# Memory values of a cross-attention block: four projection groups of 512 columns in place of eight of 256

## The chip, the cores and the metric

One Trainium2 chip, all 8 of its NeuronCores, one launch. Each core computes 128 of the 1024 rows of the output; the cores exchange nothing. The metric is the device time of the slowest core, in microseconds.

## The reference, cut to what matters

A decoder layer with a mixer, a cross-attention into 256 memory tokens and an MLP. The change touches `v`, the values of the cross-attention:

```
h = h + mixer(rms_norm(h)) 
mem_n = rms_norm(mem)                                  # (256, 1024)
q = (hn @ w_cq).reshape(b, s, 4, 256)                  # 4 heads of 256 columns
kv = (mem_n @ w_ckv).reshape(b, m, 2, 4, 256)
k, v = kv[:, :, 0], kv[:, :, 1]                        # v: (256 tokens, 4 heads x 256 columns)
p = softmax(einsum('bshd,bmhd->bhsm', q, k) / sqrt(256))
h = h + einsum('bhsm,bmhd->bshd', p, v) @ w_co
h = h + relu(rms_norm(h) @ w_ff1)**2 @ w_ff2
y = rms_norm(h)
```

## The kernel before, in words

Every engine has an order of work written out by hand; semaphores tie the engines together, and no planner is at work. Every engine takes its instructions strictly in that order.

**Split operands.** Matrices are multiplied as high and low parts in fp32r. A weight unit is 512 rows by 512 columns (1 MB). SyncE loads it into a raw place; ScalarE rounds it to the high part (`weight_hi`, L313); VectorE subtracts to get the low part (`weight_lo`, L349), in one, two or four pieces; TensorE waits for the piece (`wait_unit`) and then runs three matmuls for each 128 rows (`three`, L1125 high by high, L1126, L1127). Results of TensorE go through the same pair: ScalarE writes the high part from PSUM (`split_hi`, L313, or L314 with a scale), VectorE the low part (`split_lo`, L318, L319). A low part of a result counts up a semaphore that TensorE waits for where it reads the result or writes the PSUM bank again.

**Places.** There are eight places for units. SyncE issues the loads in the order of the units, each after the unit that held the place is used up (`freed`, and `w_used` counted by W_USED). Units 14, 17, 24 and 25 (`U_V2`) hold the weights of the memory values: 14 and 17 the columns of heads 0 and 1, 24 and 25 those of heads 2 and 3; 18 and 19 are the second half of the mixer's output product (`U_OUT_B`), 20 to 23 `U_CQ`, 26 to 29 `U_CO`, from 30 on the MLP.

**Memory values.** V2 is 256 tokens (two blocks `mb`) by 1024 columns. Group i of eight covers head h and token block mb (`h, mb = divmod(i, 2)`): eight steps k of three matmuls, with 128 columns of mem^T stationary and 256 columns of weights moving, so 24 matmuls. Then `mem_values_hi(i)` on ScalarE (L314) and `mem_values_lo(i)` on VectorE (L319), 128x256 each. The groups take banks 3, 2, 3, 2, 3, 6, 3, 3. Group i waits for the low part of the last group that had its bank (`kv2_lo`, `bank_before`), groups 1 and 5 for something else.

**Where the groups stand.** TensorE: groups 0 and 1 around the turn of the attention's output (`turn(O)`), ahead of the two products of U_OUT_B; group 2, then `turn_rows(r1, 1)`, then group 3, ahead of the four products of U_CQ; groups 4 to 7 between the softmax steps, in this order: `scores(0)`, `scores(1)`, first half of 4, `turn_q2(1)`, second half of 4, `turn_probs(0)`, 5, `turn_probs(1)`, `scores(2)`, `scores(3)`, 6, `cross_attend(0)`, `cross_attend(1)`, `turn_probs(2)`, `turn_cross(0)`, 7, `turn_probs(3)`, `cross_attend(2)`, `turn_cross(1)`, then the products of U_CO (L1464 on), with `cross_attend(3)`, `turn_cross(2)` and `turn_cross(3)` inside. `turn_*` are transposes on TensorE (L1131). `cross_attend(h)` multiplies the probabilities of head h by its values.

ScalarE in the same stage, in order: `exponentials(0)`, `cross_q_hi(1)`, `exponentials(1)`, `mem_values_hi(4)`, `probs_hi(0)`, `weights_hi(U_CO)`, `mem_values_hi(5)`, `probs_hi(1)`, `exponentials(2)`, `exponentials(3)`, `mem_values_hi(6)`, `cross_out(0)`, `cross_out(1)`, `probs_hi(2)`, `cross_out_hi(0)`, `weights_hi(U_CO + 1)`, `mem_values_hi(7)`, `probs_hi(3)`, `cross_out(2)`, `cross_out_hi(1)`, `weights_hi(U_CO + 2)`, `cross_out(3)`, `cross_out_hi(2)`, `weights_hi(U_CO + 3)`. VectorE has the low parts in the same order: `probs_lo(0)`, `weights_lo(U_CO)`, `mem_values_lo(5)`, `probs_lo(1)`, `maxima(2)` and so on.

Of the kernel before, what the change touches and what calls it, by code (L numbers as in the profile page):

```python
# [34 lines left out]
MB = N_MEM // P  # L35
# [12 lines left out]
U_V2 = (14, 17, 24, 25)  # L48
# [53 lines left out]

MEM_BANK = (3, 3, 3, 3, 4, 6, 7, 6) + (3, 2, 3, 2, 3, 6, 3, 3)


def bank_before(n):

    return max((m + 1 for m in range(n) if MEM_BANK[m] == MEM_BANK[n]), default=KC)  # L110

# [13 lines left out]
def build(nc, first, x_later, x_rows, x_own, mem_t, mem_rows, weights, small, w_spatial, v_gain, final_gain, y):  # L125
# [104 lines left out]
    SSM, RSM = stat(MB), stat(MB)  # L230
# [67 lines left out]
    def tok(n, width=P):  # L298
        return slice(n * width, (n + 1) * width)
# [56 lines left out]
    def freed(u):  # L356

        if u in W_USED:
            return w_used, used_count(u)
        if u >= U_FF + 2:  # L360
            for g in range(FG):
                if u == ff1_unit(g, 1):
                    return ff1_done, g + 1
                if u == ff2_unit(g, 1):
                    return ff2_used, g + 1
        return {U_K + 1: (k_done, HEADS), U_Q + 1: (group_done, group_count("Q")), U_U + 1: (group_done, group_count("U")),
                U_V + 1: (group_done, group_count("V7")), U_K2 + 1: (kv2_done, 4), U_K2 + 3: (kv2_done, KC),
                U_OUT_B: (r1.done, 1), U_OUT_B + 1: (r1.done, 2), U_CQ + 2: (q2_done, 1), U_CQ + 3: (q2_done, 2),
                U_V2[1]: (kv2_done, KC + 4), U_V2[3]: (kv2_done, 2 * KC), U_CO + 2: (r2.done, 1), U_CO + 3: (r2.done, 2)}[u]

    block = nc.Block()
    with block:
# [126 lines left out]
        def _(act):  # L499
# [174 lines left out]
            weights_hi(act, U_V2[1])  # L674

            def mem_values_hi(i):
                h, mb = divmod(i, MB)
                act.wait_ge(kv2_done, KC + i + 1)
                split_hi(V2[:, 0, mb, tok(h, QUART)], PS[:, MEM_BANK[KC + i], quarts[0]], RSM[:, mb:mb + 1]).then_inc(kv2_hi, 1)

            weights_hi(act, U_OUT_B)
            mem_values_hi(0)
            merged_hi(2)
            weight_hi(act, U_OUT_B + 1, 0)
            mem_values_hi(1)
# [13 lines left out]

            rows_hi(r1, 0, H1_T, G_CROSS)  # L700
            weights_hi(act, U_CQ)
            mem_values_hi(2)
            rows_hi(r1, 1, H1_T, G_CROSS)
            weights_hi(act, U_CQ + 1)
            rows_square(r1, 0, 0)
            rows_square(r1, 0, 1)
            mem_values_hi(3)
            weights_hi(act, U_CQ + 2, U_CQ + 3)

            def cross_q(c):  # L710
# [34 lines left out]
            exponentials(0)  # L745
            cross_q_hi(1)
            exponentials(1)
            mem_values_hi(4)
            probs_hi(0)
            weights_hi(act, U_CO)  # L750
            mem_values_hi(5)
            probs_hi(1)
            exponentials(2)
            exponentials(3)
            mem_values_hi(6)
            cross_out(0)
            cross_out(1)
            probs_hi(2)
            cross_out_hi(0)
            weights_hi(act, U_CO + 1)  # L760
            mem_values_hi(7)
            probs_hi(3)
            cross_out(2)
            cross_out_hi(1)
# [53 lines left out]
        def _(dve):  # L818
# [124 lines left out]
                last.then_inc(mt_lo, 1)  # L943

            def mem_values_lo(i):
                h, mb = divmod(i, MB)
                dve.wait_ge(kv2_hi, KC + i + 1)
                split_lo(V2[:, 1, mb, tok(h, QUART)], PS[:, MEM_BANK[KC + i], quarts[0]], V2[:, 0, mb, tok(h, QUART)], RSM[:, mb:mb + 1]).then_inc(kv2_lo, 1)

            for h in range(HEADS):  # L950
                if h < 4:
# [44 lines left out]
            weights_lo(dve, U_V2[1])  # L996
            group_scale(O[:, quarts[1]], RO[:, 4:8], 4, RSTD_O1, o_scaled)
            weights_lo(dve, U_OUT_B)
            mem_values_lo(0)
            merged_lo(2)  # L1000
            weight_lo(dve, U_OUT_B + 1, 0)
            mem_values_lo(1)
            weight_lo(dve, U_OUT_B + 1, 1)

            def add_rows(r, c, bank):
# [12 lines left out]
            weight_lo(dve, U_CQ, 0)  # L1018
            add_rows(r1, 1, 5)
            weight_lo(dve, U_CQ, 1)  # L1020
            mem_values_lo(2)
            rows_lo(r1, 1, H1_T, G_CROSS)
            weights_lo(dve, U_CQ + 1)
            mem_values_lo(3)
            weights_lo(dve, U_CQ + 2, U_CQ + 3)

            def cross_q_lo(c):
# [44 lines left out]
            mem_values_lo(6)  # L1072
            probs_lo(2)
            cross_out_lo(0)
            weights_lo(dve, U_CO + 1)
            mem_values_lo(7)
            probs_lo(3)
            cross_out_lo(1)
            weights_lo(dve, U_CO + 2)
# [41 lines left out]
        def _(pe):  # L1121
            mm = nc.tensor.matmul

            def three(out, s_hi, s_lo, m_hi, m_lo, first, last):
                mm(out, s_hi, m_hi, start=first, stop=False)  # L1125
                mm(out, s_hi, m_lo, start=False, stop=False)  # L1126
                return mm(out, s_lo, m_hi, start=False, stop=last)  # L1127
# [230 lines left out]

            def mem_values(i, ks=range(KC)):

                h, mb = divmod(i, MB)
                if ks[0] == 0:

                    if i == 0:
                        pe.wait_ge(mt_lo, 2)
                    elif i == 1:
                        pe.wait_ge(o_done, 2)
                    elif i == 5:
                        pe.wait_ge(q2_scaled, 1)
                    else:  # L1370
                        pe.wait_ge(kv2_lo, bank_before(KC + i))
                for k in ks:
                    u = U_V2[2 * (h // 2) + k // 4]
                    wait_unit(u, k % 4)
                    cols = quarts[h % 2]
                    last = three(PS[:, MEM_BANK[KC + i], quarts[0]], MEM_HI[:, k, tok(mb)], MEM_LO[:, k, tok(mb)],
                                 W_HI[PLACE[u]][:, k % 4, cols], W_LO[PLACE[u]][:, k % 4, cols], k == 0, k == KC - 1)
                    if i % 4 == 3 and k == 3:
# [4 lines left out]
            rows_product(merged, merged_ready, 4, U_OUT_A, lo_half).then_inc(w_used, 1)  # L1383
            rows_product(merged, merged_ready, 5, U_OUT_A + 1, lo_half).then_inc(w_used, 1)
            mem_values(0, lo_half)
            mem_values(1, lo_half)
            mem_values(0, hi_half)
            pe.wait_ge(o_scaled, 2)
            turn(lambda k: O[:, tok(k)], 0, (2, 3), (2, 3)).then_inc(mt_turned, 1)
            mem_values(1, hi_half)  # L1390
            rows_product(merged, merged_ready, 4, U_OUT_B, hi_half).then_inc(r1.done, 1)
            rows_product(merged, merged_ready, 5, U_OUT_B + 1, hi_half, lambda: turn_rows(r1, 0)).then_inc(r1.done, 1)
            mem_values(2)
            turn_rows(r1, 1)
# [28 lines left out]
            def turn_probs(h):  # L1423
                pe.wait_ge(s_exp, h + 1)
                if h:
                    pe.wait_ge(pt_lo, h)
                else:
                    pe.wait_ge(kv2_lo, KC + 4)
                turn(lambda mb: E[:, h, tok(mb)], 2, range(MB), range(MB)).then_inc(pt_turned, 1)

            def cross_attend(h):
                pe.wait_ge(pt_lo, h + 1)

                pe.wait_ge(kv2_lo, KC + (MB * h + MB if h else 6))
                if h == 1:
                    pe.wait_ge(q2_scaled, 2)
                elif h >= 2:
                    pe.wait_ge(xv_scaled, h - 1)
                for mb in range(MB):
                    last = three(PS[:, cross_bank(h), quarts[0]], P_T[h % 2][:, 0, tok(mb)], P_T[h % 2][:, 1, tok(mb)],  # L1440
                                 V2[:, 0, mb, tok(h, QUART)], V2[:, 1, mb, tok(h, QUART)], mb == 0, mb == MB - 1)
                last.then_inc(xv_done, 1)

            def turn_cross(h):
                pe.wait_ge(xv_scaled, h + 1)
                if h >= 2:
# [12 lines left out]
            scores(3)
            mem_values(6)  # L1460
            cross_attend(0)
            cross_attend(1)
            turn_probs(2)
            turn_cross(0)  # L1464
            mem_values(7)
            turn_probs(3)
            cross_attend(2)
            turn_cross(1)

            def out_ready(k):  # L1470
                return o2_lo, 1 + k // 2
# [115 lines left out]
```

## Time and profile before

| what | us |
|---|---|
| median of 2 runs (349.38 to 349.76) | 349.57 |
| the profiled execution, its own time | 349.91 |
| its span on the slowest core, core 2 | 347.5 |
| spans of the eight cores | 340.4 to 347.5 |
| granted TensorE clock, mean of a core | 0.983 (core 2) to 0.998 (core 0) |

The span is the time from a core's first to its last instruction; some 2.4 us of the profiled execution lie around it. Times in rows are microseconds from the start of the span of the core named. A matmul's record is longer than the step to the next one, since matmuls overlap: the pace is read from starts.

### The profile page before, as it was taken

The page shows a single profiled execution, that of the slowest core. Times are in us where ns is not written, and L with a number is a line of the kernel's source. Part 1 is how long each engine was busy: PE and PEld are TensorE (multiplying, and loading weights), DVE is VectorE, ACT ScalarE, POOL GpSimd, SP SyncE. Part 2 cuts the span into 40 slices and gives each one's busy share as a digit, 9 for nine tenths or more (in the row PEclk, how much of TensorE's full clock was granted, in tenths as well). Part 3 has the DMA queues.
Part 4 walks back from the last instruction along what each step waited for, and adds up shares of the span by engine and source line. Part 5 has one row for each costly group of instructions (what it writes and reads, how often), then busy time and mean ns, then how long its engine had stood idle before and what let it go on. Part 6 is the DMA issues. An engine that isn't in the chain of part 4 may idle for free.

```text
span 347.5 us, 4542 instructions; the slowest of 8 cores (340.4 to 347.5 us)
## 1 busy us (share of the span) xinstructions
PE 330.7 (95%) x1774; PEld 284.1 (82%) x1774; DVE 254.8 (73%) x289; ACT 235.8 (68%) x324; POOL 33.3 (10%) x40
## 2 busy tenths in 40 slices
PE   6999999998899999989999999999979999999992
PEld 5888888887688899979988888997758888888881
DVE  1774207996937888798757888869849977897863
ACT  4777824848747858495527498687879887778542
POOL 1000020000000552335010010000120000000001
PEclk9999999999999999996999999999998999999998
DMA  7999806308474130553059859759999999999701
GB/s 179 336 303 342 293 6 238 111 10 247 154 267 181 60 121 2 215 181 151 1 193 355 279 180 323 292 178 316 304 361 354 346 330 350 343 347 354 302 0 60
DMA packets 12404, 77.90 MB, mean 224 GB/s; under 512 B 1504, under 2 KB 1504, under 8 KB 3936
## 3 DMA queue, kind: packets, MB, share of 16 engines
q1 hardware_dynamic: 12240, 77.60, 65.0%
q8 instruction: 14, 0.23, 0.3%
q10 hardware_dynamic: 144, 0.02, 0.1%
q14 instruction: 6, 0.05, 0.0%
HBM read 77.09 MB, written 0.52 MB: 223 GB/s over the span
## 4 chain that ended last, share of the span: by engine, by line
PE 72%; DVE 14%; DMA 6%; ACT 4%; issue 2%; POOLq 0%; POOL 0%; DVEq 0%; ACTq 0%
PE ps L1125 21%; PE ps L1127 20%; PE ps L1126 20%; DVE w_lo L349 6%; DMA w_raw<-weights 4%; PE ps L1131 4%; DVE keys_T L318 3%; PE ps L1261 3%; DVE keys_scaled L847 1%; DMA gains_and_bias<-small 1%; ACT w_hi L313 1%; PE ps L1201 1%; DVE q_T_lo L318 1%; PE ps L1202 1%; DVE a_T L318 1%
## 5 line engine op out<-in xcount | busy, mean ns | idle before, releaser
L349 DVE TENSOR_TENSOR w_lo<-w_raw,w_hi 128x1024 fp32r<-128x1024 f32 (+1 forms) x88 | 135.3, 1575 | 30.2 <-ACT w_hi L313 30.1
L313 ACT ACTIVATE w_hi<-w_raw 128x1024 fp32r<-128x1024 f32 (+1 forms) x88 | 112.6, 1330 | 12.9 <-DMA w_raw<-weights 12.8
L1125 PE MATMUL ps<-w_hi,h_T 128*128 128x512 f32 x80 | 32.8, 411 | 2.6 <-DVE w_lo L349 2.2
L1125 PE MATMUL ps<-w_hi,xT_hi 128*128 128x512 f32 x80 | 31.6, 395 | 1.2 <-DVE w_lo L349 1.2
L1127 PE MATMUL ps<-w_hi,h_T 128*128 128x512 f32 x80 | 32.0, 400 | 0.0
L1126 PE MATMUL ps<-w_lo,h_T 128*128 128x512 f32 x80 | 31.8, 398 | 0.0
L1127 PE MATMUL ps<-w_hi,xT_lo 128*128 128x512 f32 x80 | 31.2, 390 | 0.0
L1126 PE MATMUL ps<-w_lo,xT_hi 128*128 128x512 f32 x80 | 31.2, 390 | 0.0
L1125 PE MATMUL ps<-w_hi,ff_hidden_T 128*128 128x512 f32 x64 | 25.0, 390 | 0.0
L1127 PE MATMUL ps<-w_hi,ff_hidden_T 128*128 128x512 f32 x64 | 24.9, 389 | 0.0
L1126 PE MATMUL ps<-w_lo,ff_hidden_T 128*128 128x512 f32 x64 | 24.9, 389 | 0.0
L1127 PE MATMUL ps<-xT_hi,w_lo 128*128 128x512 f32 x60 | 23.4, 389 | 0.0
L1126 PE MATMUL ps<-xT_lo,w_hi 128*128 128x512 f32 x60 | 23.4, 389 | 0.0
L1125 PE MATMUL ps<-xT_hi,w_hi 128*128 128x512 f32 x60 | 23.3, 389 | 0.0
L1125 PE MATMUL ps<-memT_hi,w_hi 128*128 128x256 f32 x64 | 19.3, 302 | 1.9 <-DVE w_lo L349 1.9
L1125 PEld LDWEIGHTS ps<-w_hi,h_T 128*128 128x128 f32 x80 | 15.5, 193 | 6.4 <-issue 2.6
L313 ACT ACTIVATE keys_T<-keys_scaled 64x512 fp32r<-64x512 f32 x16 | 10.1, 630 | 15.0 <-DVE keys_scaled L847 14.9
L893 DVE TENSOR_TENSOR_SCAN one_minus_beta<-one_minus_beta 128x1024 f32<-128x1024 f32 x8 | 18.2, 2282 | 2.4 <-ACT one_minus_beta L585 2.2
L469 POOL TENSOR_TENSOR beta<-beta,one_minus_beta 128x1023 f32<-128x1023 f32 x8 | 16.5, 2066 | 24.3 <-DVE one_minus_beta L893 24.3
L1125 PEld LDWEIGHTS ps<-w_hi,xT_hi 128*128 128x128 f32 x80 | 15.0, 188 | 4.6 <-issue 1.6
L1126 PE MATMUL ps<-memT_lo,w_hi 128*128 128x256 f32 x64 | 18.5, 290 | 0.0
L1125 PE MATMUL ps<-w_hi,memT_hi 128*128 128x256 f32 x64 | 18.5, 289 | 0.0
(212 smaller groups left out, 728.5 us busy)
## 6 DMA issues: line engine op xcount, KB each, us to landing
w_raw<-weights SPq DMA_DIRECT2D x58, 1024.0 KB, 9.7
x_rows<-x_rows SPq DMA_DIRECT2D x4, 1024.0 KB, 20.2
x_and_key_weights<-first SPq DMA_DIRECT2D x7, 512.0 KB, 10.9
x_later<-x_later SPq DMA_DIRECT2D x4, 512.0 KB, 16.0
w_raw_A<-weights SPq DMA_DIRECT2D x1, 1024.0 KB, 6.0
w_raw_B<-weights SPq DMA_DIRECT2D x1, 1024.0 KB, 10.0
memT<-mem_t SPq DMA_DIRECT2D x1, 1024.0 KB, 5.9
mem_rows<-mem_rows SPq DMA_DIRECT2D x1, 1024.0 KB, 5.9
```

Source lines behind the costliest of these rows:

```text
L313: return nc.scalar.activation(out, src, ACT.Copy)
L318: return nc.vector.tensor_tensor(out, src, f32(hi), ALU.subtract)
L349: dve.tensor_tensor(piece(W_LO, u, j), raw_piece(u, j), f32(piece(W_HI, u, j)), ALU.subtract).then_inc(w_lo, 1)
L469: pool.tensor_tensor(BETA[h % 3][:, 0:SEQ - 1], BETA[h % 3][:, 0:SEQ - 1], M[h % 2][:, 1:SEQ], ALU.mult).then_inc(weighed, 1)
L847: nc.vector.tensor_tensor(KS[:, i % 2, :], PS[:, i, :] if half else K_RAW[:, i, :], R[:, halves[half]], ALU.mult).then_inc(k_scaled, 1)
L893: nc.vector.tensor_tensor_scan(m, m, m, 1.0, ALU.mult, ALU.bypass).then_inc(scanned, 1)
L1125: mm(out, s_hi, m_hi, start=first, stop=False)
L1126: mm(out, s_hi, m_lo, start=False, stop=False)
L1127: return mm(out, s_lo, m_hi, start=False, stop=last)
L1131: last = nc.tensor.transpose(PS[:, bank, tok(q)], chunk(k), ident[:, :])
L1201: mm(out, Q_HI[:, odd, f, :], KT[:, f, odd, halves[half]], start=True, stop=False)
L1261: last = mm(PS[:, 2, tok(h % 4)], A_T[h % 2][:, part, tok(tb)], V[:, tb, h, :], start=tb == 0 and part == 0, stop=tb == TB - 1 and part == 1)
```

## The change

The eight groups become four of 512 columns: group i covers two heads c and one token block (`c, mb = divmod(i, 2)`), so a group fills a whole PSUM bank and is still 24 matmuls. There are four evictions on ScalarE and four on VectorE, 128x512 each. The banks are 3, 2, 3, 3. The places in the three written orders are new, and so are the counts that others wait for.

```diff
-MEM_BANK = (3, 3, 3, 3, 4, 6, 7, 6) + (3, 2, 3, 2, 3, 6, 3, 3)
+MEM_BANK = (3, 3, 3, 3, 4, 6, 7, 6) + (3, 2, 3, 3)
...
-                U_V2[1]: (kv2_done, KC + 4), U_V2[3]: (kv2_done, 2 * KC), 
+                U_V2[1]: (kv2_done, KC + 2), U_V2[3]: (kv2_done, KC + 4), 
...
@@ ScalarE; VectorE has the same moves, with mem_values_lo and weights_lo
             weights_hi(act, U_OUT_B)
-            mem_values_hi(0)
             merged_hi(2)
             weight_hi(act, U_OUT_B + 1, 0)
-            mem_values_hi(1)
+            mem_values_hi(0)
             weight_hi(act, U_OUT_B + 1, 1)
...
             weights_hi(act, U_CQ)
-            mem_values_hi(2)
             rows_hi(r1, 1, H1_T, G_CROSS)
...
-            mem_values_hi(3)
+            mem_values_hi(1)
             weights_hi(act, U_CQ + 2, U_CQ + 3)
...
             exponentials(1)
-            mem_values_hi(4)
             probs_hi(0)
             weights_hi(act, U_CO)
-            mem_values_hi(5)
+            mem_values_hi(2)
             probs_hi(1)
             exponentials(2)
             exponentials(3)
-            mem_values_hi(6)
             cross_out(0)
...
             weights_hi(act, U_CO + 1)
-            mem_values_hi(7)
+            mem_values_hi(3)
             probs_hi(3)
...
@@ TensorE
             def mem_values(i, ks=range(KC)):
-                h, mb = divmod(i, MB)
+                c, mb = divmod(i, MB)
                 if ks[0] == 0:
                     if i == 0:
                         pe.wait_ge(mt_lo, 2)
                     elif i == 1:
                         pe.wait_ge(o_done, 2)
-                    elif i == 5:
-                        pe.wait_ge(q2_scaled, 1)
                     else:
-                        pe.wait_ge(kv2_lo, bank_before(KC + i))
+                        pe.wait_ge(kv2_lo, KC + (1, 3)[i - 2])
...
             mem_values(0, lo_half)
-            mem_values(1, lo_half)
-            mem_values(0, hi_half)
+            mem_values(0, range(4, 6))
             pe.wait_ge(o_scaled, 2)
             turn(lambda k: O[:, tok(k)], 0, (2, 3), (2, 3)).then_inc(mt_turned, 1)
-            mem_values(1, hi_half)
+            mem_values(0, range(6, KC))
             rows_product(merged, merged_ready, 4, U_OUT_B, hi_half).then_inc(r1.done, 1)
             rows_product(merged, merged_ready, 5, U_OUT_B + 1, hi_half, lambda: turn_rows(r1, 0)).then_inc(r1.done, 1)
-            mem_values(2)
+            mem_values(1, lo_half)
             turn_rows(r1, 1)
-            mem_values(3)
+            mem_values(1, hi_half)
...
-                    pe.wait_ge(kv2_lo, KC + 4)
+                    pe.wait_ge(kv2_lo, KC + 2)
...
             def cross_attend(h):
                 pe.wait_ge(pt_lo, h + 1)
-                pe.wait_ge(kv2_lo, KC + (MB * h + MB if h else 6))
+                pe.wait_ge(kv2_lo, KC + (2 if h < 2 else 4))
...
             scores(1)
-            mem_values(4, lo_half)
+            mem_values(2, lo_half)
             turn_q2(1)
-            mem_values(4, hi_half)
+            mem_values(2, range(4, 6))
             turn_probs(0)
-            mem_values(5)
+            mem_values(2, range(6, KC))
             turn_probs(1)
             scores(2)
             scores(3)
-            mem_values(6)
+            mem_values(3, lo_half)
             cross_attend(0)
             cross_attend(1)
             turn_probs(2)
             turn_cross(0)
-            mem_values(7)
+            mem_values(3, hi_half)
             turn_probs(3)
+            turn_cross(1)
             cross_attend(2)
-            turn_cross(1)
```

## Rows read from the trace of the kernel before

**Rows 1.** The page's first line.
```profile
span 347.5 us, 4542 instructions; the slowest of 8 cores (340.4 to 347.5 us)
```

**Rows 2.** TensorE's longest waits on core 2, and a window: busy us (instructions).
```profile
PE ps L1125 <- DVE w_lo L349: 5.2, 3, 2.2
...
262.00:341.00 79.00, 79.00 (x359) 65.12 (x358) 65.29 (x37) 58.35 (x47) 0.19 (x1) 0.99 0.83 293
```

**Rows 3.** Timeline of TensorE, core 2: start us, length us, instruction.
```profile
201.89 0.40 PE L1125 MATMUL ps<-w_hi,h_T 128*128 128x512 f32 x1
...
211.22 0.40 PE L1127 MATMUL ps<-w_hi,h_T 128*128 128x512 f32 x1
...
223.05 0.28 PE L1125 MATMUL ps<-w_hi,memT_hi 128*128 128x256 f32 x1
...
225.81 0.28 PE L1127 MATMUL ps<-w_hi,memT_lo 128*128 128x256 f32 x1
```

**Rows 4.** Groups of instructions, VectorE: count | busy us, mean ns | idle before.
```profile
L319 DVE SCALAR_TENSOR_TENSOR values<-ps,row_stats,values 128x512 fp32r<-128x512 f32 x8 | 6.0, 751 | 6.9 <-ACT values L314 6.8
...
L319 DVE SCALAR_TENSOR_TENSOR mem_values<-ps,row_stats,mem_values 128x256 fp32r<-128x256 f32 x8 | 3.8, 481 | 0.9 <-ACT mem_values L314 0.9
```

**Rows 5.** Timelines of ScalarE, VectorE and TensorE, 186 to 194 us.
```profile
186.15 2.01 ACT L313 ACTIVATE w_hi<-w_raw 128x1024 fp32r<-128x1024 f32 x2 [2.36 <-DMA w_raw<-weights]
...
189.52 0.48 DVE L319 SCALAR_TENSOR_TENSOR mem_values<-ps,row_stats,mem_values 128x256 fp32r<-128x256 f32 x1
189.91 0.60 DVE L319 SCALAR_TENSOR_TENSOR heads_T<-ps,gains_and_bias,heads_T 128x128 fp32r<-128x128 f32 x2
...
191.96 1.22 DVE L349 TENSOR_TENSOR w_lo<-w_raw,w_hi 128x1024 fp32r<-128x1024 f32 x1
...
190.57 0.50 PE L1125 MATMUL ps<-w_hi,heads_T 128*128 128x512 f32 x1 [0.32 <-DVE heads_T L319]
...
193.83 0.66 PE L1131 MATMUL ps<-identity,h 128*128 128x128 f32 x4 [0.25 <-DVE h L1007]
```

**Rows 6.** Timeline of TensorE, the softmax stage.
```profile
216.44 0.60 PE L1131 MATMUL ps<-identity,cross_q 128*128 128x128 f32 x4
...
218.32 0.38 PE L1131 MATMUL ps<-identity,scores_exp 128*128 128x128 f32 x2
...
221.41 0.38 PE L1131 MATMUL ps<-identity,scores_exp 128*128 128x128 f32 x2
...
227.72 0.36 PE L1125 MATMUL ps<-w_hi,memT_hi 128*128 128x256 f32 x1
...
230.68 0.38 PE L1131 MATMUL ps<-identity,scores_exp 128*128 128x128 f32 x2
...
231.75 0.48 PE L1125 MATMUL ps<-w_hi,cross_out_T 128*128 128x512 f32 x1
```

**Rows 7.** Timeline of ScalarE, the softmax stage.
```profile
218.89 0.38 ACT L313 ACTIVATE probs_T<-ps 128x256 fp32r<-128x256 f32 x1
...
235.77 0.38 ACT L313 ACTIVATE cross_out_T<-ps 128x256 fp32r<-128x256 f32 x1 [0.95 <-PE ps L1131]
236.05 2.00 ACT L313 ACTIVATE w_hi<-w_raw 128x1024 fp32r<-128x1024 f32 x2
```

**Rows 8.** Timeline of VectorE, the softmax stage.
```profile
222.52 0.48 DVE L319 SCALAR_TENSOR_TENSOR mem_values<-ps,row_stats,mem_values 128x256 fp32r<-128x256 f32 x1
...
229.57 2.36 DVE L349 TENSOR_TENSOR w_lo<-w_raw,w_hi 128x1024 fp32r<-128x1024 f32 x2 [0.46 <-ACT w_hi L313]
231.85 0.48 DVE L319 SCALAR_TENSOR_TENSOR mem_values<-ps,row_stats,mem_values 128x256 fp32r<-128x256 f32 x1
```

**Rows 9.** Core 1's waits of TensorE, 140 to 200 us; windows of cores 1 and 2 (the 0.50 and 1.00 behind the engines are the granted clock).
```profile
PE ps L1125 <- DVE w_lo L349: 2.7, 2, 2.2
...
158.00:162.00 4.00, 4.00 (x37) 4.00 (x36) 3.98 (x11) 3.40 (x6) 3.30 (x4) 1.00 0.35 139
...
158.00:162.00 4.00, 4.00 (x21) 4.00 (x19) 4.00 (x10) 3.21 (x6) 2.83 (x3) 0.50 0.43 174
```

More of the change, by code:

```diff
@@ L368, in freed @@
                 U_OUT_B: (r1.done, 1), U_OUT_B + 1: (r1.done, 2), U_CQ + 2: (q2_done, 1), U_CQ + 3: (q2_done, 2),
-                U_V2[1]: (kv2_done, KC + 4), U_V2[3]: (kv2_done, 2 * KC), U_CO + 2: (r2.done, 1), U_CO + 3: (r2.done, 2)}[u]
+                U_V2[1]: (kv2_done, KC + 2), U_V2[3]: (kv2_done, KC + 4), U_CO + 2: (r2.done, 1), U_CO + 3: (r2.done, 2)}[u]
     block = nc.Block()
@@ L676, in mem_values_hi @@
             def mem_values_hi(i):
-                h, mb = divmod(i, MB)
+                c, mb = divmod(i, MB)
                 act.wait_ge(kv2_done, KC + i + 1)
-                split_hi(V2[:, 0, mb, tok(h, QUART)], PS[:, MEM_BANK[KC + i], quarts[0]], RSM[:, mb:mb + 1]).then_inc(kv2_hi, 1)
+                split_hi(V2[:, 0, mb, halves[c]], PS[:, MEM_BANK[KC + i], :], RSM[:, mb:mb + 1]).then_inc(kv2_hi, 1)
             weights_hi(act, U_OUT_B)
-            mem_values_hi(0)
             merged_hi(2)
             weight_hi(act, U_OUT_B + 1, 0)
-            mem_values_hi(1)
+            mem_values_hi(0)
             weight_hi(act, U_OUT_B + 1, 1)
@@ L945, in mem_values_lo @@
             def mem_values_lo(i):
-                h, mb = divmod(i, MB)
+                c, mb = divmod(i, MB)
                 dve.wait_ge(kv2_hi, KC + i + 1)
-                split_lo(V2[:, 1, mb, tok(h, QUART)], PS[:, MEM_BANK[KC + i], quarts[0]], V2[:, 0, mb, tok(h, QUART)], RSM[:, mb:mb + 1]).then_inc(kv2_lo, 1)
+                split_lo(V2[:, 1, mb, halves[c]], PS[:, MEM_BANK[KC + i], :], V2[:, 0, mb, halves[c]], RSM[:, mb:mb + 1]).then_inc(kv2_lo, 1)
             for h in range(HEADS):
@@ L998, in _ @@
             weights_lo(dve, U_OUT_B)
-            mem_values_lo(0)
             merged_lo(2)
             weight_lo(dve, U_OUT_B + 1, 0)
-            mem_values_lo(1)
+            mem_values_lo(0)
             weight_lo(dve, U_OUT_B + 1, 1)
@@ L1020, in _ @@
             weight_lo(dve, U_CQ, 1)
-            mem_values_lo(2)
             rows_lo(r1, 1, H1_T, G_CROSS)
             weights_lo(dve, U_CQ + 1)
-            mem_values_lo(3)
+            mem_values_lo(1)
             weights_lo(dve, U_CQ + 2, U_CQ + 3)
@@ L1062, in _ @@
             inverse(1)
-            mem_values_lo(4)
             probs_lo(0)
             weights_lo(dve, U_CO)
-            mem_values_lo(5)
+            mem_values_lo(2)
             probs_lo(1)
@@ L1071, in _ @@
             inverse(3)
-            mem_values_lo(6)
             probs_lo(2)
@@ L1075, in _ @@
             weights_lo(dve, U_CO + 1)
-            mem_values_lo(7)
+            mem_values_lo(3)
             probs_lo(3)
@@ L1359, in mem_values @@
             def mem_values(i, ks=range(KC)):
-                h, mb = divmod(i, MB)
+                c, mb = divmod(i, MB)
                 if ks[0] == 0:
@@ L1367, in mem_values @@
                         pe.wait_ge(o_done, 2)
-                    elif i == 5:
-                        pe.wait_ge(q2_scaled, 1)
                     else:
-                        pe.wait_ge(kv2_lo, bank_before(KC + i))
+                        pe.wait_ge(kv2_lo, KC + (1, 3)[i - 2])
                 for k in ks:
-                    u = U_V2[2 * (h // 2) + k // 4]
+                    u = U_V2[2 * c + k // 4]
                     wait_unit(u, k % 4)
[L1375 to L1378, printed above, removed]
+                    last = three(PS[:, MEM_BANK[KC + i], :], MEM_HI[:, k, tok(mb)], MEM_LO[:, k, tok(mb)],
+                                 W_HI[PLACE[u]][:, k % 4, :], W_LO[PLACE[u]][:, k % 4, :], k == 0, k == KC - 1)
+                    if mb == MB - 1 and k == 3:
                         last.then_inc(w_used, 1)
```

## The prediction, made before the changed kernel ran

> **What bounds the kernel now.** I read the spans of the cores first, then the waits of TensorE, then the order of time on TensorE, ScalarE and VectorE around the moved lines. The span of the slowest core is 347.5 us [rows 1]. TensorE is what fills it: from 262 us to the end of the matmuls it stands busy for all of 79 us [rows 2], and the waits of the whole span that end with a weight's low part come to 5.2 us in three pieces, the longest 2.2 us [rows 2]. So a microsecond saved or lost on TensorE's own row is a microsecond of the time, unless another engine is just behind it. In the MLP (from 262 us) none is: TensorE never waits there. What the change does before 245 us therefore reaches the end whole, as long as the loads keep up.
>
> Two places bound it otherwise. Around 187 to 194 us TensorE follows VectorE: the load of U_OUT_B lands at 186.15 us, ScalarE and VectorE split it, and TensorE gets its `heads_T` at 190.57 and the summed row at 193.83, both after a short wait [rows 5]. Around 235 to 245 us the chain of waits runs through the splitting of weights, but that stretch hangs on TensorE: `weights_hi(U_CO + 3)` starts at 236.05 behind `cross_out_hi(2)`, which waited 0.95 us for a transpose [rows 7].
>
> **Part 1, the matmuls: 192 of 256 columns become 96 of 512.** Pace from starts: 42 matmuls of 512 columns go from 201.89 to 211.22, so (211.22 - 201.89) / 41 = 0.2276 us each; 24 of 256 columns go from 223.05 to 225.81, 0.1200 each [rows 3]. Two small ones cost 0.2400, one large 0.2276: 0.0124 us saved per pair, 96 x 0.0124 = 1.2 us in all. The number of groups' matmuls on the path matters: 24 pairs stand before 190 us (old groups 0 and 1), 24 between 195 and 202 us, 48 in the softmax stage.
> The Trainium skill (TensorE: Matmul & The Clock Gate, section "Wait — 56ns, not 53.3ns?") gives warm matmuls their columns at full clock plus a fixed 2.5 ns each. By that rule a pair would save 2.5 ns, not 12.4, and the 96 pairs 0.24 us; the rows of this kernel show the larger figure, and they decide.
>
> **Part 2, around U_OUT_B (182 to 194 us).** The first 24 pairs save 0.3 us of matmul, but TensorE waits for VectorE behind them, so that goes into a wait. What counts is VectorE's chain from the landing at 186.15. Before, two evictions lie in it, each 0.39 to 0.40 us to the next start (189.52 to 189.91 for the first [rows 5]). After, one of 128x512: by its own form 0.751 us against 0.481 [rows 4], that is 0.39 + 0.27 = 0.66 in the chain. 2 x 0.39 - 0.66 = 0.12, say 0.15 us earlier at 193.83. Bounds: 0 (the chain doesn't shorten) and 0.4 (all that `heads_T` gains by no longer standing behind an eviction, at 190.57).
>
> **Part 3, around turn_rows(r1, 1) (195 to 202 us).** The 24 pairs give 0.3 us. The transposes in the middle want the second summed half of the row; it was ready before they came, and they stay where they were to 0.1 us. So U_CQ starts 0.15 + 0.3 = 0.45 us earlier (bounds 0 and 0.7). The products of U_CQ follow unchanged. The loads of units 24 and 25 are freed by the same matmuls and move with them.
>
> **Part 4, the softmax stage: a new wait on bank 3.** I keep the clock of before here (the 0.45 comes off at the end). New group 2 fills the whole bank 3 and new group 3 wants the same bank, so it waits for `mem_values_lo(2)`. Before, group 6 stood behind group 4 in that bank with group 5 and two heads' scores between them, and found it free.
> When TensorE is ready: `turn_q2(1)` comes at 216.44 + 12 x (0.2276 - 0.1200) = 217.73. The transposes cost 218.32 - 216.44 - 12 x 0.12 = 0.44 [rows 6]. Six matmuls: 1.37. `turn_probs(0)` at 219.54. Then before had 221.41 - 218.32 = 3.09 for 24 small ones, so 0.21 beside them: 219.54 + 0.21 + 1.37 = 221.12 for `turn_probs(1)`; it, and the scores of two heads, took 223.05 - 221.41 = 1.64 [rows 3, 6]. Ready at 222.76.
> When the bank is free: `probs_hi(0)` followed its transposes by 218.89 - 218.32 = 0.57, of which 0.14 was ScalarE still at an eviction that is now gone [rows 6, 7], so it starts at 219.54 + 0.43 = 219.97. Behind it ScalarE splits U_CO and VectorE its low part, and only then comes the eviction: 222.52 - 218.89 = 3.63 from one to the other [rows 7, 8]. 219.97 + 3.63 + 0.75 + 0.05 for the semaphore = 224.4. The wait is 224.4 - 222.76 = 1.6 us. Its bounds: 1.3, if the eviction from PSUM costs only as much over the 128x256 row as this one costs in the chain (0.66), and starts a little sooner; 2.0, with the full 0.57.
> Behind the waiting instruction on TensorE stand the first half of group 3, both `cross_attend`, the transposes of head 2 and of the output, and through them everything that ScalarE and VectorE evict later; only `maxima` and the exponentials of heads 2 and 3, whose scores are done, run on meanwhile, and nobody waits for them.
>
> **Part 5, a second new wait, ahead of cross_attend(2).** Head 2 now needs all four groups (KC + 4); before it needed six of eight, and group 7 was needed by head 3 only, inside the products of U_CO. Group 3's first half starts at 224.4 and ends at 227.13. From `cross_attend(0)` (225.81 + 0.12 = 225.93) to group 7's first matmul was 227.72 - 225.93 = 1.79 [rows 3, 6]: second half at 228.92. Group 7 took 230.68 - 227.72 = 2.96, of it 0.08 beside 24 small matmuls; twelve large ones make 2.81: 231.73. Two pairs of transposes, 0.27: ready at 232.0.
> VectorE first has `weights_lo(U_CO + 1)`: it started 229.57 - 225.93 = 3.64 after `cross_attend(0)` and took 231.85 - 229.57 = 2.28 [rows 8]: 227.13 + 3.64 + 2.28 = 233.05 (the high part, from ScalarE, is there by 232.7). Then 0.75 + 0.05: 233.85. The wait is 1.85 us (bounds 1.5 and 2.2, by the same terms). `turn_cross(1)` has been moved ahead of it and is in the 0.27.
> After it, before and now agree: `cross_attend(2)`, then U_CO, with all later transposes the same distance behind. `cross_out_hi(2)` and the weights behind it wait for TensorE's transpose as before, so ScalarE's and VectorE's chain to 245 us moves along.
>
> **The loads.** Unit 31 is freed earlier (after the first half of group 3), unit 32 some 1.1 us later (after group 3), and unit 33 behind it with `cross_attend(3)`, as late as TensorE itself. SyncE's queue is in order, so the MLP's loads move with unit 33. The MLP's first products want these after 245 us. I count 0; if the loads came late as well it would cost at most the further 1 us by which they are moved.
>
> **Sum.** Parts 4 and 5: 1.6 + 1.85 = 3.45 us of new waits, less 48 x 0.0124 = 0.6: +2.85. Less 0.45 of parts 2 and 3: +2.4 us. The profiled execution would take 349.91 + 2.4 = 352.3. It stands 0.3 above the median of the runs, so the prediction for the median is 349.57 + 2.4 = 352.0. With the bounds added (waits 2.8 to 4.2; parts 2 and 3 from 0 to 0.7) the case itself reaches from 349.57 + 2.8 - 0.6 - 0.7 = 351.1 to 349.57 + 4.2 - 0.6 = 353.2.
>
> **Rival 1, on the other side: the waits are absorbed.** The stretch from 235 to 245 us, where the splitting of weights is last, would be bound by VectorE's own work and not by the transpose before it. Then VectorE works through weights while TensorE waits, both new waits come back as shorter waits there, and what is left is the gain: 349.57 - 0.45 - 0.6 = 348.5. It decides if by `turn_cross(2)` ScalarE has U_CO + 3 already split. For it: VectorE is busy nearly without a break there. Against it: ScalarE takes instructions in order, and it sat idle 0.95 us for the transpose ahead of those weights [rows 7]. 348.5 to 349.6, chance 0.13.
>
> **Rival 2, the clock.** TensorE's granted clock falls from 2.4 to 1.2 GHz in places after a wait. On core 2 a wait near 155 us (part of the 5.2 us [rows 2]) is followed by a window at 0.50; on core 1 a wait of 2.2 us is followed by 1.00 [rows 9]. At 0.50 core 2 ran 21 matmuls in 4 us where core 1 ran 37 [rows 9], so a stretch of half clock 4 us long costs about 4 x (1 - 21/37) = 1.7 us. If one new wait brings such a drop on the slowest core: 352.0 + 1.7 = 353.7; both: 355.4. For it: the second wait is 1.85 us long, near the 2.2 that did it. Against it: waits of like length passed without one.
> The Trainium skill (TensorE: Matmul & The Clock Gate, section "A second HAM failure mode: psum-queue depth-cycling") tells of a kernel whose short idle times between groups, as PSUM banks are cycled, made the clock swing. By that rule this rival is what new bank waits bring; the trace agrees only in part, 0.50 after one wait and 1.00 after another. Chance 0.29.
>
> **Rival 3, one wait only.** `mem_values_lo(2)` comes as worked out, but the second wait is not met, because the first has given VectorE the time to be through U_CO + 1 by then. It would decide if VectorE's start there hung on nothing of TensorE's; but ScalarE's part of that unit stands behind `cross_out_hi(0)`, which needs a transpose. 352.0 - 1.85 = 350.2, chance 0.13.
>
> **Chances.** The forecast 0.42, rival 1 0.13, rival 2 0.29, rival 3 0.13, something I don't see 0.03. The range leaves out the lower part of rival 1 and the case of two drops: 349.3 to 354.4. A measurement of this kernel can tell about 2%, 7.0 us, from no change: below 342.6 only something unseen, 0.01; above 356.6 a clock that falls three times, 0.02; within 0.97.
>
> **What the profile would show.** Right: TensorE waits for VectorE's `mem_values` (L319) twice, 1.6 us ahead of the first matmul of group 3 and 1.85 us ahead of `cross_attend(2)`; 96 matmuls of 512 columns with mem^T high or low standing, 0.228 us apart; U_CQ's first matmul 0.45 us earlier against the start of the U_OUT_A products; no wait of TensorE in the MLP. Wrong: no wait on L319 in the softmax stage, or the stretch from `turn_cross(2)` to the first MLP matmul shorter than before by as much as the waits; or a granted clock below 1.00 right behind them.

## The result, and the profile after

The changed kernel took 352.3 us (median of 19 runs) against 349.3 us before (18 runs): the medians lie 3.0 us apart. The ratio of the executions in which neither die ran at a lowered clock is 1.0073, with a 95% interval from 1.0051 to 1.0094. On the 349.57 us of the prediction that is 2.55 us more; 2.4 had been forecast. It is slower by 0.7%, and inside 2%.

The two profiled executions can't be set side by side on core 2: its span is 347.5 and 347.6 us, because what it lost ahead of the changed stage differs. Before, it came to the first matmul of U_OUT_A at 177.09 us, 4.6 us behind core 7, after a wait of 1.9 us near 155 us and a window at a granted clock of 0.50; in the profile after it came there at 174.59, 2.7 us behind core 7. Core 7 was disturbed least in both, and its span went from 340.4 to 342.7 us. The view of the cores, of the kernel before:

```profile
core 2: 347.5 us, clock 0.983
...
core 7: 340.4 us, clock 0.996
```

and of the changed kernel:

```profile
core 2: 347.6 us, clock 0.993
...
core 7: 342.7 us, clock 0.997
```

So the stages are compared on core 7. Five matmuls mark them: the first of U_OUT_A, of U_CQ, of the scores, of U_CO and of the MLP. The timeline of TensorE on core 7, kernel before:

```profile
172.53 0.44 PE L1125 MATMUL ps<-w_hi,gated_T 128*128 128x512 f32 x1
...
196.13 0.40 PE L1125 MATMUL ps<-w_hi,h_T 128*128 128x512 f32 x1
...
207.70 0.39 PE L1125 MATMUL ps<-mem_keys_T,cross_q_T 128*128 128x256 f32 x1
...
225.99 0.48 PE L1125 MATMUL ps<-w_hi,cross_out_T 128*128 128x512 f32 x1
...
239.51 0.50 PE L1125 MATMUL ps<-w_hi,h_T 128*128 128x512 f32 x1 [0.47 <-DVE h_T L319]
...
251.46 0.39 PE L1127 MATMUL ps<-w_hi,h_T 128*128 128x512 f32 x1
254.03 0.47 PE L1125 MATMUL ps<-w_hi,h_T 128*128 128x512 f32 x1 [2.19 <-DVE w_lo L349]
```

The same of the changed kernel (L1117 to L1119 are the old L1125 to L1127, L1123 the old L1131), with the matmuls around the two new waits; the last two lines of each view are a wait in the MLP that both kernels have:

```profile
171.94 0.44 PE L1117 MATMUL ps<-w_hi,gated_T 128*128 128x512 f32 x1
...
195.43 0.39 PE L1117 MATMUL ps<-w_hi,h_T 128*128 128x512 f32 x1
...
206.97 0.39 PE L1117 MATMUL ps<-mem_keys_T,cross_q_T 128*128 128x256 f32 x1
...
216.21 0.28 PE L1119 MATMUL ps<-mem_keys_T,cross_q_T 128*128 128x256 f32 x1
...
217.94 0.50 PE L1117 MATMUL ps<-w_hi,memT_hi 128*128 128x512 f32 x1 [1.45 <-DVE mem_values L319]
218.29 0.40 PE L1118 MATMUL ps<-w_lo,memT_hi 128*128 128x512 f32 x1
...
220.84 0.28 PE L1117 MATMUL ps<-mem_values,probs_T 128*128 128x256 f32 x1
...
225.68 0.38 PE L1123 MATMUL ps<-identity,cross_out 128*128 128x128 f32 x2
227.60 0.36 PE L1117 MATMUL ps<-mem_values,probs_T 128*128 128x256 f32 x1 [1.54 <-issue]
...
228.38 0.40 PE L1117 MATMUL ps<-w_hi,cross_out_T 128*128 128x512 f32 x1
...
241.79 0.50 PE L1117 MATMUL ps<-w_hi,h_T 128*128 128x512 f32 x1 [0.49 <-DVE h_T L319]
...
253.72 0.40 PE L1119 MATMUL ps<-w_hi,h_T 128*128 128x512 f32 x1
256.29 0.47 PE L1117 MATMUL ps<-w_hi,h_T 128*128 128x512 f32 x1 [2.17 <-DVE w_lo L349]
```

From mark to mark the lengths were 23.60, 11.57, 18.29 and 13.52 us; now they are 23.49, 11.54, 21.41 and 13.41. All of the loss, 3.12 us, is in the stage from the scores to U_CO. Both new waits stand in it. The loss then goes through to the end: the MLP begins 2.28 us later than before, and the span of the core is 2.3 us longer. The idle time in brackets counts from the end of a matmul's record. The wait as the path feels it counts from where the next one would have begun: 217.94 - (216.21 + 0.12) = 1.61 us ahead of group 3, and 227.60 - (225.68 + 0.13) = 1.79 us ahead of `cross_attend(2)`. 1.64 and 1.85 had been forecast. The profile names no releaser for the second ("issue"), so it is read off VectorE's timeline on the same core:

```profile
214.87 2.36 DVE L349 TENSOR_TENSOR w_lo<-w_raw,w_hi 128x1024 fp32r<-128x1024 f32 x2 [0.53 <-ACT w_hi L313]
217.14 0.75 DVE L319 SCALAR_TENSOR_TENSOR mem_values<-ps,row_stats,mem_values 128x512 fp32r<-128x512 f32 x1
...
224.48 2.36 DVE L349 TENSOR_TENSOR w_lo<-w_raw,w_hi 128x1024 fp32r<-128x1024 f32 x2 [0.47 <-ACT w_hi L313]
226.75 0.74 DVE L319 SCALAR_TENSOR_TENSOR mem_values<-ps,row_stats,mem_values 128x512 fp32r<-128x512 f32 x1
```

Each low part of the memory values stands directly behind the two pieces of a U_CO unit (U_CO for group 2, U_CO + 1 for group 3). It ends at 217.89 and 227.49; TensorE goes on at 217.94 and 227.60. The granted clock of that stretch is 1.00, as the windows of core 7 show (the figure ahead of the DMA share):

```profile
200.00:240.00 40.00, 36.98 (x197) 30.60 (x196) 30.62 (x47) 28.24 (x47) 0.00 (x0) 1.00 0.82 286
```

### The profile page after: what moved, and what is told of

It reads as the page before. It is cut to its first block, busy times and chain, and to the rows that moved or that the text cites. A ratio compares the mean times of both kernels' runs of the same rounds, so it can differ in the third digit from the quotient of the medians.

```text
span 347.5 us, 4338 instructions; the slowest of 8 cores (342.7 to 347.6 us)
## 1 busy us (share of the span) xinstructions
PE 327.6 (94%) x1678; PEld 275.9 (79%) x1678; DVE 254.3 (73%) x285; ACT 235.1 (68%) x320; POOL 33.3 (10%) x40
## 4 chain that ended last, share of the span: by engine, by line
PE 74%; DVE 10%; DMA 9%; ACT 3%; issue 1%; POOL 1%; POOLq 0%; SPq 0%; ACTq 0%
PE ps L1117 22%; PE ps L1119 22%; PE ps L1118 22%; DMA w_raw<-weights 8%; DVE w_lo L349 6%; PE ps L1123 3%; ACT w_hi L313 2%; PE ps L1253 2%; DVE one_minus_beta L889 1%; DMA gains_and_bias<-small 1%; DVE a_T L318 1%; PE ps L1193 1%; PE ps L1194 1%; PE ps L1155 1%; POOL row_stats L461 1%
## 5 line engine op out<-in xcount | busy, mean ns | idle before, releaser
L1117 PE MATMUL ps<-w_hi,h_T 128*128 128x512 f32 x80 | 32.8, 410 | 2.6 <-DVE w_lo L349 2.2
L1117 PE MATMUL ps<-w_hi,xT_hi 128*128 128x512 f32 x80 | 31.8, 397 | 1.5 <-DVE w_lo L349 1.5
L1119 PE MATMUL ps<-w_hi,h_T 128*128 128x512 f32 x80 | 32.0, 400 | 0.0
L1119 PE MATMUL ps<-w_hi,xT_lo 128*128 128x512 f32 x80 | 31.2, 390 | 0.0
L1117 PE MATMUL ps<-w_hi,ff_hidden_T 128*128 128x512 f32 x64 | 25.0, 391 | 0.0
L1119 PE MATMUL ps<-w_hi,ff_hidden_T 128*128 128x512 f32 x64 | 24.9, 390 | 0.0
L1119 PE MATMUL ps<-xT_hi,w_lo 128*128 128x512 f32 x60 | 23.4, 389 | 0.0
L1117 PE MATMUL ps<-xT_hi,w_hi 128*128 128x512 f32 x60 | 23.3, 389 | 0.0
L1117 PEld LDWEIGHTS ps<-w_hi,h_T 128*128 128x128 f32 x80 | 15.5, 193 | 6.4 <-issue 2.6
L1117 PE MATMUL ps<-memT_hi,w_hi 128*128 128x256 f32 x64 | 18.7, 292 | 1.5 <-DVE w_lo L349 1.5
L1117 PEld LDWEIGHTS ps<-w_hi,xT_hi 128*128 128x128 f32 x80 | 15.0, 188 | 5.2 <-issue 1.6
L1119 PE MATMUL ps<-memT_hi,w_lo 128*128 128x256 f32 x64 | 18.1, 282 | 0.0
```

## The experiments

The theory: the change costs two waits of TensorE, one for a bank and one for an eviction, both set by the order in which ScalarE and VectorE take their work; all else of it is a small gain. Rival A: each wait costs just its own length, so that taking it away gives it back whole. Rival B: the splitting of weights bounds the stretch up to the MLP, the waits are hidden in it, and the loss has another cause. Rival C: the larger groups themselves cost.

The experiments ran on three chips. The first granted the cores a mean clock of 0.91 to 0.96 in most executions, so its four kernels ran once more on two others, where the cores had 0.98 to 1.00 in the profiled executions and these stages ran at full clock. The stages below are from there, as the median of the eight cores; before was traced once only, in the profile above. The changed kernel was traced twice, and its stage from the scores to U_CO was 21.40 and 21.39 us.

### Group 3 in another bank

```diff
-MEM_BANK = ... + (3, 2, 3, 3)
+MEM_BANK = ... + (3, 2, 3, 1)
+TURN_BANK = (0, 0, 1, 0)          # turn_cross(h), in place of h % 2
...
-                        pe.wait_ge(kv2_lo, KC + (1, 3)[i - 2])     # for i == 3
+                        pe.wait_ge(q2_lo, 2)
```

`turn_cross(1)`, which had bank 1, now takes bank 0 after `turn_cross(0)` and waits for its low part.

> The changed kernel with group 3 of the memory values in bank 1 in place of bank 3 (so it has nothing to wait for), and the transposes of the cross output in banks 0, 0, 1, 0 in place of 0, 1, 0, 1. Theory (two waits, the second tied to ScalarE's and VectorE's order): TensorE's 1.6 us wait for mem_values ahead of group 3 is gone, but VectorE's maxima and ScalarE's exponentials of heads 2 and 3 still stand behind the eviction of group 2, so turn_cross(0) meets a short new wait (about 0.6 us) and the wait ahead of cross_attend(2) stays at 1.8 to 1.9 us: about 1.0 us less than the changed kernel, ratio to before about 1.004 (350.7 us). Rival A (each wait costs its own length): 1.6 us less, 1.0027. Rival B (the waits are absorbed by the splitting of weights up to 245 us, and the slower time has another cause): no less than the changed kernel, 1.007.

Measured: median 365.5 us against 364.6 of before on that chip. At its clocks this has no interval and decides nothing. Again at full clock:

> The kernel of e1_bank1 again, for its stages at full clock. Theory: from the scores to the first product of U_CO 20.2 us (changed kernel 21.4), with the wait on bank 3 gone, a new wait at turn_cross(0) and the wait ahead of cross_attend(2) kept; from there to the MLP 13.4.

Measured: 20.02 us from the scores to U_CO (changed kernel 21.40, both as the median of the eight cores) and 13.42 from there. The waits of TensorE on core 4 (us in all, times, longest us):

```profile
PE ps L1120 <- issue: 1.3, 1, 1.3
...
PE ps L1126 <- ACT cross_out L734: 0.3, 1, 0.3
```

The wait on the bank is gone, a wait at `turn_cross(0)` for `cross_out` has come, and the one ahead of `cross_attend(2)` is still there. The gain is 1.38 us, between the 1.0 and 1.2 of the two forecasts and the 1.6 of rival A: the second wait came out 0.2 to 0.3 us shorter than worked out (1.58 us from where the next matmul would have begun). So a part of the wait comes back elsewhere. Rival B is out, since the gain went through to the MLP (13.42 against 13.41).

### The eviction of group 2 ahead of U_CO

```diff
-            weights_hi(act, U_CO)
             mem_values_hi(2)
+            weights_hi(act, U_CO)
...
-            weights_lo(dve, U_CO)
             mem_values_lo(2)
+            weights_lo(dve, U_CO)
```

> The changed kernel with the eviction of group 2 ahead of the splitting of U_CO, on ScalarE and on VectorE, and nothing else. Theory: the first wait of TensorE (1.6 us) shrinks to about 0.1 us, but the same work stands in front of weights_lo(U_CO + 1), so the second wait ends where it did and grows to about 3.2 us: the time stays within 0.3 us of the changed kernel, 1.007. Rival A (each wait costs its own length): 1.5 us less than the changed kernel, 1.003.

Measured: 366.7 us against 364.6 on the first chip, again without an interval. At full clock:

> The kernel of e2_order again, for its stages at full clock. Theory: from the scores to the first product of U_CO 21.2 us (changed kernel 21.4), the first wait gone and its time in the waits at turn_cross(0) and ahead of cross_attend(2). Rival A (each wait costs its own length): 19.8.

Measured: 21.06 us from the scores to U_CO. The waits of core 3:

```profile
PE ps L1117 <- issue: 1.3, 1, 1.3
...
PE ps L1123 <- ACT cross_out L731: 0.9, 1, 0.9
```

The first `cross_out` of ScalarE, on this core and then on core 7 of the changed kernel:

```profile
221.58 0.82 ACT L731 ACTIVATE cross_out<-ps,row_stats 128x256 f32<-128x256 f32 x2
...
221.75 0.48 ACT L731 ACTIVATE cross_out<-ps,row_stats 128x256 f32<-128x256 f32 x1 [0.93 <-PE ps L1119]
```

This is the run that tells most. The first wait, 1.6 us, is gone, and the stage is shorter by 0.34 us only. The idle time moved to `turn_cross(0)` (0.9 us by the profile). TensorE has the product of head 0 ready earlier, but ScalarE comes to `cross_out(0)` no earlier: 14.80 us behind the first matmul of the scores (206.78 on core 3), where it was 14.78 in the changed kernel. The exponentials of heads 2 and 3 stand ahead of it, and they wait for VectorE's `maxima(2)`, which now starts 1.0 us later, behind the eviction and the weights. The first theory had put all of it into the wait ahead of `cross_attend(2)`, up to 3.2 us; that wait became shorter, 1.58 us. The sum was nearly right (within 0.3 us was forecast), its place was not. Rival A, which wanted 19.8 us, is out.

### cross_attend(2) inside the first product of U_CO

```diff
             turn_cross(1)
-            cross_attend(2)
...
-            rows_product(..., 4, U_CO, lo_half, lambda: cross_attend(3))
+            rows_product(..., 4, U_CO, lo_half, lambda: (cross_attend(2), cross_attend(3)))
...
             probs_hi(3)
-            cross_out(2)
             cross_out_hi(1)
+            cross_out(2)
```

> The changed kernel with cross_attend(2) moved into the first product of U_CO, behind its first six matmuls and just ahead of cross_attend(3); cross_out_hi(1) on ScalarE goes ahead of cross_out(2). The first wait stays at 1.6 us. Theory: the second wait, 1.85 us with nothing of TensorE's to do in it, is filled by six matmuls of 512 columns (1.4 us) and shrinks to about 0.4 us: 1.2 us less than the changed kernel (1.0 to 1.4), ratio about 1.004 (350.6 us). Rival B (absorbed later): the same time as the changed kernel, 1.007.

Measured: ratio 1.0042 (0.9987 to 1.0096), too wide to tell. Again at full clock:

> The kernel of e3_fill again, for its stages at full clock. Theory: from the scores to the first product of U_CO 18.8 us, from there to the MLP 14.9, together 33.7 (changed kernel 34.8): 1.1 us of the second wait filled (1.0 to 1.4). Rival B: 34.8.

Measured: 18.83 and 14.98, together 33.80 (changed kernel 34.82): 1.02 us less. Six matmuls that had stood behind the wait now fill most of it; 0.2 us comes back as a wait for `cross_out_T`. The waits of core 4:

```profile
PE ps L1117 <- DVE mem_values L319: 1.4, 1, 1.4
...
PE ps L1117 <- DVE cross_out_T L318: 0.2, 1, 0.2
```

### Both

> Both edits of e1_bank1 and e3_fill on the changed kernel. Theory: both waits are gone but for 0.5 us each, 2.2 us less than the changed kernel: ratio to before about 1.001 (349.7 us, 0.9995 to 1.003). Rival A (each wait costs its own length): 3.0 us less, 0.9985. Rival B (absorbed): 1.007.

Measured on the first chip: 365.2 us against 364.6, without an interval. On the second:

> The same kernel as e4_bank1_fill, beside the others on one chip. Theory: from the scores to the MLP 32.5 us at full clock, 2.3 us less than the changed kernel; ratio to before 1.001 (0.999 to 1.003).

> The changed kernel itself, beside the others on one chip. Theory: ratio to before 1.007 (1.005 to 1.009), and 0.006 above e7_bank1_fill_again.

Measured: 1.0017 (0.9986 to 1.0048) for both edits, 1.0069 (1.0043 to 1.0094) for the changed kernel beside it. The two intervals overlap a little. In the stages it is plain: 17.66 + 14.77 = 32.43 us against 21.39 + 13.41 = 34.80, so 2.37 us less. The two edits alone gave 1.38 and 1.02: they add up. This kernel has all the large matmuls of the change, and of the 3.0 us that the two stages had lost together (34.82 against 31.81) 0.6 is left.

### The first half of the change alone

The groups of heads 0 and 1 are two of 512 columns, those of heads 2 and 3 four of 256 as before:

```diff
-MEM_BANK = ... + (3, 2, 3, 2, 3, 6, 3, 3)
+MEM_BANK = ... + (3, 2, 3, 6, 3, 3)
...
             scores(1)
-            mem_values(4, lo_half)
+            mem_values(2, lo_half)
...
```

(with the places of the changed kernel ahead of U_CQ).

> Only the first half of the change: the groups of heads 0 and 1 are two of 512 columns, placed as in the changed kernel, and those of heads 2 and 3 stay four of 256 in the places and banks of before. Theory (the slower time comes from the softmax stage alone): 0.1 to 0.6 us less than before, from the first product of U_OUT_A to the first product of U_CQ; from the scores to the first product of U_CO 18.3 us as before. Ratio 0.998 to 1.000. Rival C (the larger groups themselves cost, by their evictions or their loads): half of the 2.5 us, 1.003.

Measured: 0.9966 (0.9939 to 0.9994). On core 7:

```profile
172.46 0.44 PE L1127 MATMUL ps<-w_hi,gated_T 128*128 128x512 f32 x1
...
195.60 0.39 PE L1127 MATMUL ps<-w_hi,h_T 128*128 128x512 f32 x1
...
207.14 0.38 PE L1127 MATMUL ps<-mem_keys_T,cross_q_T 128*128 128x256 f32 x1
...
225.42 0.48 PE L1127 MATMUL ps<-w_hi,cross_out_T 128*128 128x512 f32 x1
```

23.14 us to U_CQ where before had 23.60, and 18.28 from the scores to U_CO as before. These larger groups cost nothing by themselves, and parts 2 and 3 of the change are worth 0.46 us on a core like this. The ratio asks for 1.2 us, but its interval reaches to 0.2, so it holds what the stages show. Rival C is out.

### Two further moves

```diff
-            turn_cross(0)
-            mem_values(3, hi_half)
+            mem_values(3, range(4, 5))
+            turn_cross(0)
+            mem_values(3, range(5, KC))
...
             cross_out_hi(1)
+            weight_hi(act, U_CO + 2, 0)
             cross_out(2)
-            weights_hi(act, U_CO + 2)
+            weight_hi(act, U_CO + 2, 1)
```

> e4_bank1_fill with two more moves: turn_cross(0) stands behind the first three matmuls of group 3's second half, and ScalarE splits the first piece of U_CO + 2 ahead of cross_out(2). Theory: the 0.6 us wait for cross_out at turn_cross(0) is filled, and VectorE, which stood idle 1.9 us for that piece, is early enough that TensorE's wait of 0.3 us for cross_out_T goes too: 0.6 to 0.9 us less than e4_bank1_fill; from the scores to the MLP 31.6 us against 34.8 of the changed kernel and 31.8 of before. Ratio to before 0.997 to 1.000. Rival B (the splitting of weights bounds this stretch whatever TensorE does): no less than e4_bank1_fill, 1.001 to 1.002.

Measured: 0.9988 (0.9960 to 1.0015), and in the stages 17.13 + 15.08 = 32.21 us: only 0.22 less, not 0.6 to 0.9. Of the waits of core 7 one is new:

```profile
PE ps L1121 <- issue: 0.6, 1, 0.6
```

The wait at `turn_cross(0)` is filled, and one ahead of `cross_attend(2)` has come back: TensorE is there earlier, VectorE isn't, as `mem_values_lo(3)` still stands behind both pieces of U_CO + 1. The next edit moves the second piece behind it, on VectorE alone:

```diff
-            weights_lo(dve, U_CO + 1)
+            weight_lo(dve, U_CO + 1, 0)
             mem_values_lo(3)
             probs_lo(3)
             cross_out_lo(1)
+            weight_lo(dve, U_CO + 1, 1)
             weights_lo(dve, U_CO + 2)
```

> e6_tuned with VectorE's second piece of U_CO + 1 moved behind the eviction of group 3, probs_lo(3) and cross_out_lo(1). Theory: in e6_tuned the 0.6 us won at turn_cross(0) went into a wait of 0.9 us ahead of cross_attend(2), because group 3's low part stood behind that piece on VectorE; now it is ready within 0.1 us: 0.7 us less (0.4 to 0.9), from the scores to the MLP 31.5 us (31.3 to 31.8; before 31.8, changed kernel 34.8), ratio to before 0.997 to 1.000. Rival B (VectorE's whole work between there and 243 us bounds the stretch, in any order): 32.2 us as in e6_tuned, 0.999.

Measured: 0.9986 (0.9956 to 1.0016); stages 17.12 + 14.34 = 31.46 us, 0.75 less than the last and 3.4 less than the changed kernel. Core 5:

```profile
206.22 0.39 PE L1122 MATMUL ps<-mem_keys_T,cross_q_T 128*128 128x256 f32 x1
...
223.34 0.48 PE L1122 MATMUL ps<-w_hi,cross_out_T 128*128 128x512 f32 x1
...
237.68 0.50 PE L1122 MATMUL ps<-w_hi,h_T 128*128 128x512 f32 x1 [0.49 <-DVE h_T L322]
```

No wait of TensorE is left between the scores and the MLP but the 0.5 us for `h_T`, which before has too. The two stages take 31.46 us against 31.81 of before. All of the 0.35 us is matmul time: from start to start the matmuls of the memory values take 11.38 us here (core 5) and 11.73 before (core 7), where the pace had promised 0.60 less. With 0.46 of parts 2 and 3 that makes 0.8 us, too little for these intervals: by the stages this is the fastest kernel, by the runs it can't be told from before, nor from the first half alone.

Medians of the eight cores, us:

| kernel | scores to U_CO | U_CO to MLP | sum |
|---|---|---|---|
| before | 18.29 | 13.52 | 31.81 |
| changed | 21.40 | 13.41 | 34.82 |
| evictions of group 2 first | 21.06 | 13.42 | 34.49 |
| `cross_attend(2)` inside | 18.83 | 14.98 | 33.80 |
| group 3 in another bank | 20.02 | 13.42 | 33.44 |
| both | 17.66 | 14.77 | 32.43 |
| both, two further moves | 17.13 | 15.08 | 32.21 |
| the same, VectorE reordered | 17.12 | 14.34 | 31.46 |

## Where the prediction held and where it did not, step by step

- **What bounds the kernel.** Held up to the MLP: on core 7 the later start of the MLP, 2.28 us, reached the end. From U_OUT_A to the MLP the stages with the 0.46 us of the first half add up to 3.12 - 0.11 - 0.03 - 0.46 = 2.52 us, and the ratio asks for 2.55. But the prediction overlooked a place. It read TensorE's waits from 262 us on, and named "no wait of TensorE in the MLP" as a sign of being right. A wait of 2.2 us for a weight's low part stands in the MLP ahead of 262 us, on every core, before and after. It could have taken in the loss and did not: on core 7 the last matmul ahead of it starts 11.95 us behind the first of the MLP, now 11.93, and the step over it is 2.57 us in both. The weights that it waits for stand on ScalarE behind the evictions of the MLP's first product (before, at 248.49 and 249.12 us, the first after ScalarE had waited 2.04 us for TensorE; the weights at 249.66, their low part on VectorE at 251.59), so they come as late as TensorE itself. That this wait moved along was not worked out beforehand.
- **Part 1, 0.0124 us a pair.** The term that was mis-sized. 48 pairs should save 0.60 us of the softmax stage. On core 7 the matmuls of the memory values took 11.73 us there before and 11.43 in the changed kernel: 0.30. With the waits, 1.61 + 1.79 - 0.30 = 3.10, close to the 3.12 measured. Two things make up most of the missing 0.30. The pace had been read from the product of U_CQ; inside these groups a step took 0.230 us on average and not 0.2276, some 0.13 over 48. And the first step behind the wait took 218.29 - 217.94 = 0.35 and not 0.23, which is 0.12 more. Why the pace is slower there stays open.
- **Parts 2 and 3, 0.45 us.** The first half alone gives 0.46, but how it is made up was partly wrong, so the close sum is in part luck. On core 7 TensorE does not wait for VectorE around U_OUT_B, neither before nor with the first half changed: the 24 pairs there saved 0.26 us of matmul time directly, not 0.15 by way of VectorE's chain, and the 24 pairs of part 3 saved 0.23 and not 0.30. In the profile of the changed kernel core 7 gained only 0.11, as its products of U_OUT_B took 4.45 us where before had 4.11; on core 2 of its repeat the whole stretch was 23.10. On most cores of every profile the stretch from U_OUT_A to U_CQ takes 24 us and more, so the gain can't be read there.
- **Part 4, the wait on bank 3, 1.6 us.** 1.61. Both of its ends came within 0.1 us of where they had been worked out. Moving the group to another bank took it away.
- **Part 5, the wait ahead of cross_attend(2), 1.85 us.** 1.79. Both of its ends came 0.2 to 0.3 us later than worked out, counted from the scores: group 3's first half took 220.84 - 217.94 = 2.90 us behind the first wait, where 2.73 had been put, and VectorE's weights hang on the same matmuls. It is VectorE's two pieces of U_CO + 1 and then the eviction itself; letting TensorE do six matmuls first took 1.0 us of it away, and with the second piece behind the eviction it is gone.
- **Rival 1, the waits absorbed.** Out: from U_CO to the MLP the changed kernel took 13.41 us and before 13.52. The 0.11 is not a wait taken in: 0.10 of it is the first six matmuls of U_CO, which no longer start behind a transpose (1.37 us for 1.47).
- **Rival 2, the clock.** It did not come: behind neither wait did the granted clock fall, on any of the eight cores, in this profile nor in that of the repeat; that makes 32 waits, and does not show that it can't fall there. The prediction had argued from a wait of 2.2 us that brought a drop; the one near 155 us on core 2, ahead of the window at 0.50, was 1.9 us long, so the second new wait was as long as one that was followed by a drop. And the price was too high. On the kernel before, in the MLP, where the wait of 2.2 us stands on every core, core 7 kept its clock and core 1 did not. The timeline of core 7:

```profile
249.81 0.66 PE L1131 MATMUL ps<-identity,ff_hidden 128*128 128x128 f32 x4
...
333.73 0.39 PE L1127 MATMUL ps<-w_hi,ff_hidden_T 128*128 128x512 f32 x1
```

and of core 1:

```profile
252.61 0.66 PE L1131 MATMUL ps<-identity,ff_hidden 128*128 128x128 f32 x4
...
337.82 0.39 PE L1127 MATMUL ps<-w_hi,ff_hidden_T 128*128 128x512 f32 x1
```

A window of core 1 behind that wait, with the granted clock at 0.64:

```profile
258.00:262.00 4.00, 4.00 (x15) 3.16 (x15) 4.00 (x3) 3.96 (x4) 0.00 (x0) 0.64 1.00 326
```

83.92 us on core 7 and 85.21 on core 1: a drop costs 1.3 us there, not 1.7. The other cores fall on the same two values: 85.2 us on six of the eight before, on three in the profile of the changed kernel, on four in its repeat, and 83.9 on the rest. A profiled span thus holds 1.3 us or not, whatever the change. The Trainium skill (TensorE: Matmul & The Clock Gate, "A second HAM failure mode: psum-queue depth-cycling"), weighed there, tells of a clock that swings when TensorE idles briefly and often as a kernel cycles through PSUM banks. Here one wait of 1.6 us for a bank and one of 1.8 us for an eviction, with 7.9 us of matmuls and transposes between them, made no swing.
- **Rival 3, one wait only.** Out: both came, on all eight cores.

## What to carry to other kernels

A result that fills a whole PSUM bank takes away the second buffer: before merging groups, write down for each when its bank was last read, and what stands ahead of that read on the engine that reads it. Here 1.2 us of expected matmul time (some 0.8 by the stages) was set against two waits of 3.4 us together, and the length of each could be worked out to 0.1 us from the order of three engines before anything ran. When a wait is taken away, follow the engines that stood still meanwhile: without them being early too, the idle time turns up at the next meeting point, as it did twice here.

## What the runs showed that was not expected

Moving one weight piece behind three evictions, on VectorE alone, was worth 0.75 us (32.21 to 31.46 us), about as much as the larger groups save by the stages in the whole kernel. And the profiled execution of a kernel on eight cores says little of 1%: the spans of its cores differ by 5 to 7 us, and what moved was seen only from mark to mark, where the stage from the scores to U_CO came out within 0.06 us on all eight.
